# Softmax mixers tile by tile, and another order in the input stage of the first one: a two-block transformer kernel on one Trainium2 core

## The chip, the cores and the metric

The kernel runs on one core of a Trainium2 chip, as a single launch. The metric is device time in microseconds (us); lower is better. Engines are named as in the profile: PE (TensorE matmuls), PEld (its weight loads), ACT (ScalarE), DVE (VectorE), POOL (GpSimd) and SP (SyncE, which issues the weight loads). Each engine runs its own queue in program order, and queues meet only through semaphores.

## The reference

One sequence of 256 tokens with 1024 features goes through two programs, one after the other. The first (an mLSTM layer and a stick-breaking attention layer, each with a gather-based expert layer) takes the first two thirds of the time. The second program, which the change concerns, is two layers of this form:

```python
h = h + 0.5 * swiglu(rms_norm(h, g_ffn1[i]), ...)
h = h + mixer(rms_norm(h, g_mix[i]))          # layer 0: mla_mixer, layer 1: fox_mixer
h = h + 0.5 * swiglu(rms_norm(h, g_ffn2[i]), ...)
h = h + sigmoid(rms_norm(h, g_ple[i]) @ ple_w_gate[i]) * (p[i] @ ple_w_proj[i])

def mla_mixer(hn, ...):                       # 16 heads
    c_q, c_kv, k_pe = split(hn @ w_in, [512, 768])            # k_pe: 32 columns
    q = (rms_norm(c_q) @ w_uq).reshape(..., 16, 96)           # 64 + 32 rotated
    k_nope, v = split((rms_norm(c_kv) @ w_ukv).reshape(..., 16, 128), [64])
    q, k = rms_norm(q), rms_norm(concat(k_nope, k_pe))        # per head
    q, k = rope on the last 32 columns of each
    return block_causal_attention(q, k, v) @ w_o
```

`fox_mixer` projects q, k and v directly, norms q and k per head, and adds to each logit the difference of a cumulative sum of log forget gates. `block_causal_attention` is plain causal softmax over 256 keys; queries 0 to 127 see only the first 128 keys.

## The kernel before

The program is a list of stages; every engine walks through the list with its own code for each stage. Tokens are two tiles of 128 (`NT = 2`, `t` is 0 or 1). Products are made in three passes with split operands: each weight unit (512 KB, 128 x 1024 floats, in a ring of six) is copied by ACT into a high half (`upper_part`, `split_hi`, line 708), and DVE subtracts that from the weight to get the low half (`lower_part`, `split_lo`, line 722). PE waits for the low half (`lo_ready`) before it uses a unit; SP loads unit n + 6 when unit n has been used. Evictions of PSUM tiles are shared: ACT takes t = 0, DVE t = 1.

The stages that matter here follow each other: `linear` with `mla_w_in`; a `prep` stage that turns the two latents; `mla_in`; `attend`; `linear` with `mla_w_o`; and the feed-forward stage. In the second layer, `fox_in` and `attend` stand in the same place.

- **The prep of the latents.** PE turns 6 chunks, ACT and DVE evict them into high and low parts. After that ACT squares both latents and takes the roots (lines 1870 to 1876) and DVE inverts them (2591 to 2595); the factors scale the tiles that `mla_in` evicts.
- **mla_in.** 14 units: 0 to 3 keys (half units), 4 to 9 queries, 10 to 13 values. PE (1332) goes through them in that order, puts the turns of key tile 0 ahead of the values and those of key tile 1 behind them, then waits for `roped`, turns the queries, waits for all evictions and makes the first group of scores. ACT (2366) evicts, squares keys and queries, takes roots. DVE (3201) makes the rope tables and the rotated key part, evicts, sums squares, inverts the key roots (`key_roots`), sums and rotates the queries in three pieces (`query_heads`, line 3183 on: sums at 3150, multiplies at 3191, then 3197 and 3198), and evicts turned heads (`heads_taken`, 3143). POOL (`keys_scaled`, 910) waits for `key_roots`, multiplies both key tiles by the inverse roots in four instructions, and signals once.
- **attend.** 16 heads in four groups of four. For a group g, PE makes the scores of both query tiles (1698); DVE adds the mask and takes the row maximum with one instruction for each head and tile (`shifted`, 3288, then 3293); ACT takes the exponential with the row sum (`exps`, 2467); DVE inverts the sums (`factors`, 3304); POOL, or DVE for the last group, spreads each factor over an identity matrix (`factor_rows`, 646); PE multiplies the probabilities by it, which turns and scales them (`probs_turned`, 1730, three blocks of one PSUM bank for each group, two banks in turn); DVE copies each block to SBUF (`copied`, 3322); PE makes the values (1745); ACT and DVE evict them as high and low parts of the next stage's input (`heads_out`, 2476 and 3328). In `mla_in` group 0 is begun ahead (`begun=1`), in `fox_in` groups 0 and 1, with a block of value products of PE (line 1287) between them and groups 2 and 3.

The order of the work is written out by hand in each engine's function; a semaphore's expected values are counted for each stage in `own_counts`.

## Time and profile before

| | |
|---|---|
| median of 3 runs | 2871.26 us (2866.62 to 2871.89) |
| profiled execution | 2872.18 us, its span 2870.4 us |
| PE busy over the span | 1969.1 us (69%) |
| DVE, ACT, POOL busy | 1792.6, 881.3, 1032.2 us |
| mean granted TensorE clock | 0.854 |
| `mla_in` and the turns before it | 1988.8 to 2037.5 us |
| first attention | 2037.5 to 2073.6 us |
| second attention, from its first scores | 2576.5 to 2622.4 us |

Times in the rows are from the span's start. A granted clock of 1.00 is 2.4 GHz, 0.50 is 1.2 GHz. Busy time of an engine in a stretch says how much of it is left over; a row of the timeline ends with the idle time just before the instruction and what ended it. A line number is that of the instruction, which may be a helper's. A group of rows can run one into the other on one engine, as instructions are pipelined.

### The profile page before, as it was taken

The numbers are of one execution on the slowest core, as the hardware profiler recorded it, in microseconds if no ns is written. First come the engines' busy times: TensorE is split into PE (matmuls) and PEld (weight loads), VectorE is DVE, ScalarE is ACT, GpSimd is POOL, SyncE is SP. The second block draws the span as 40 slices with busy tenths as digits, with TensorE's granted clock in tenths as the row PEclk, the third lists the DMA queues.
The fourth block names the chain that finished last, engine by engine and source line by source line (L and its number), as shares of the span: only waits on it lengthen the run. The fifth ranks groups of instructions, "written<-read, shape, count | busy, mean of one in ns | idle before, by whom it ended". The sixth has DMA issues, their size and how long they took to land.

```text
span 2870.4 us, 31339 instructions
## 1 busy us (share of the span) xinstructions
PE 1969.1 (69%) x10230; PEld 1302.3 (45%) x10230; DVE 1792.6 (62%) x3391; ACT 881.3 (31%) x1420; POOL 1032.2 (36%) x1085
## 2 busy tenths in 40 slices
PE   7999500556338645367510256999899999999999
PEld 5557200112113211233100012888688888887887
DVE  3566999605890655961689501776766776765766
ACT  3434200001121010311000001556655565565555
POOL 1003477776565674665777674000100000000000
PEclk9999755788659778679855688999999999999999
DMA  8797999999999999999999997655255556543564
GB/s 316 237 334 241 361 409 409 409 409 409 409 409 409 408 399 409 400 365 409 409 409 409 409 409 299 186 187 179 69 178 186 182 177 186 182 154 99 185 186 149
DMA packets 237517, 860.00 MB, mean 300 GB/s; under 512 B 27326, under 2 KB 27812, under 8 KB 237148
## 3 DMA queue, kind: packets, MB, share of 16 engines
q0 software_dynamic: 147456, 536.94, 47.1%
q1 hardware_dynamic: 88028, 318.85, 32.7%
q10 hardware_dynamic: 1920, 2.82, 0.3%
q8 instruction: 57, 0.93, 0.1%
q14 instruction: 56, 0.46, 0.0%
HBM read 857.43 MB, written 1.05 MB: 299 GB/s over the span
## 4 chain that ended last, share of the span: by engine, by line
PE 44%; DMA 23%; DVE 14%; issue 9%; POOL 7%; ACT 2%; DVEq 0%; SPq 0%; ACTq 0%; POOLq 0%
PE ps L1767 11%; DMA sb_arena<-in_peer_v,sb_arena 11%; PE ps L1780 8%; DMA sb_arena<-in_peer_u,sb_arena 7%; DVE sb_arena L2986 7%; PE ps L1769 6%; POOL sb_arena L905 6%; PE ps L1024 5%; PE ps L1546 3%; PE ps L1287 2%; PE ps L1495 2%; DMA sb_mod<-in_peer_v,sb_arena 1%; DVE sb_kvmod L2986 1%; DVE sb_mod L2986 1%; PE ps L1137 1%
## 5 line engine op out<-in xcount | busy, mean ns | idle before, releaser
L722 DVE TENSOR_TENSOR sb_w_lo<-sb_w,sb_w_hi 128x1024 fp32r<-128x1024 f32 (+2 forms) x387 | 457.1, 1212 | 193.4 <-ACT sb_w_hi L708 192.9
L1767 PE MATMUL ps<-sb_xT,sb_w_hi 128*128 128x512 f32 x1408 | 500.6, 398 | 0.0
L2986 DVE CUSTOM_DVE_ANT_0 sb_arena<-sb_arena,ps 128x1024 f32<-128x1024 f32 x384 | 456.2, 1218 | 61.6 <-DMA sb_arena<-in_peer_u,sb_arena 52.7
L708 ACT ACTIVATE sb_w_hi<-sb_w 128x1024 fp32r<-128x1024 f32 (+2 forms) x397 | 399.4, 1040 | 176.2 <-DMA sb_w<-in_ffn 90.8
L905 POOL DMA_INDIRECT sb_arena<-in_peer_v,sb_arena x384 | 367.6, 957 | 168.1 <-issue 103.8
L905 POOL DMA_INDIRECT sb_arena<-in_peer_u,sb_arena x384 | 361.9, 942 | 176.7 <-DVE sb_arena L2986 91.1
L1769 PE MATMUL ps<-sb_xT,sb_w_lo 128*128 128x256 f32 x1408 | 395.0, 281 | 0.0
L1546 PE MATMUL ps<-sb_arena 128*32 128x512 f32 x1536 | 246.9, 771 | 197.8 <-DMA sb_arena<-in_peer_v,sb_arena 197.7
L1767 PEld LDWEIGHTS ps<-sb_xT,sb_w_hi 128*128 128x128 f32 x1408 | 264.5, 188 | 64.8 <-issue 0.5
L1769 PEld LDWEIGHTS ps<-sb_xT,sb_w_lo 128*128 128x128 f32 x1408 | 265.9, 189 | 3.1
L1546 PEld LDWEIGHTS ps<-sb_arena 128*32 128x32 f32 x1536 | 55.6, 125 | 384.3 <-issue 384.3
L1536 PE MATMUL ps<-sb_ident,sb_arena 128*128 128x128 f32 x4 | 1.9, 473 | 323.5 <-DVE sb_arena L2996 323.5
L1579 PE MATMUL ps<-sb_w,sb_w_hi_whole 128*128 128x512 f32 x384 | 181.6, 617 | 23.6 <-DMA sb_w<-in_sb_w_q 9.6
L1780 PE MATMUL ps<-sb_w_hi,sb_arena_r 128*128 128x512 f32 x672 | 194.8, 391 | 0.0
L916 POOL TENSOR_TENSOR sb_arena<-sb_arena,sb_rs 128x512 f32<-128x512 f32 (+1 forms) x4 | 6.9, 1740 | 489.5 <-DVEq L3156 489.5
L1536 PEld LDWEIGHTS ps<-sb_ident,sb_arena 128*128 128x128 f32 x4 | 0.7, 181 | 324.6 <-DVE sb_arena L2996 324.6
L1546 PE MATMUL ps<-sb_kvmod,sb_arena 128*32 128x512 f32 x256 | 93.9, 873 | 67.6 <-DMA sb_mod<-in_peer_v,sb_arena 64.8
L1579 PEld LDWEIGHTS ps<-sb_w,sb_w_hi_whole 128*128 128x128 f32 x384 | 71.5, 196 | 136.6 <-issue 97.0
L1780 PEld LDWEIGHTS ps<-sb_w_hi,sb_arena_r 128*128 128x128 f32 x672 | 120.1, 188 | 24.6
L1024 PE MATMUL ps<-sb_w_hi,sb_xT 128*128 128x512 f32 (+1 forms) x384 | 120.2, 390 | 2.7 <-DVE sb_xT L2583 2.7
L722 POOL TENSOR_TENSOR sb_w_lo<-sb_w,sb_w_hi 128x1024 fp32r<-128x1024 f32 x10 | 24.2, 2435 | 249.6 <-ACT sb_w_hi L708 249.6
L1780 PE MATMUL ps<-sb_w_lo,sb_arena_r 128*128 128x512 f32 x336 | 104.1, 391 | 0.0
(456 smaller groups left out, 3378.9 us busy)
## 6 DMA issues: line engine op xcount, KB each, us to landing
sb_w<-in_ffn SPq DMA_DIRECT2D x264, 512.0 KB, 3.5
sb_w<-in_ada_w SPq DMA_DIRECT2D x77, 512.0 KB, 6.5
sb_w<-in_peer_w_q SPq DMA_DIRECT2D x48, 512.0 KB, 8.1
sb_w<-in_kv_w SPq DMA_DIRECT2D x32, 512.0 KB, 8.7
sb_w<-in_fox_w_in SPq DMA_DIRECT2D x24, 512.0 KB, 3.2
sb_w<-in_ma_w_vo SPq DMA_DIRECT2D x16, 512.0 KB, 6.4
sb_w<-in_sb_w_q SPq DMA_DIRECT2D x16, 512.0 KB, 13.6
sb_w<-in_sb_w_out SPq DMA_DIRECT2D x16, 512.0 KB, 13.6
```

The source lines that it names most:

```text
L708: nc.scalar.activation(columns_of(st, q, WH[:, pos % RING, :]), columns_of(st, q, W[:, pos % RING, :]), ACT.Copy).then_inc(hi_ready, 1)
L722: e.tensor_tensor(lo, w, hi.bitcast(F32), ALU.subtract).then_inc(lo_ready, 1)
L905: pool.indirect_dma_start(row_at(r), None, d[("peer_v" if kind else "peer_u") + str(layer)], bass.IndirectOffsetOnAxis(ap=(LISTED if kind ...
L1024: ins = mm(PS[:, st["pairs"][q % PAIRS][t], 0:width], lhs(a, 2 * u + k, t), w[b][:, k, :], start=u + k + n == 0, stop=u == per - 1 and k = ...
L1287: ins = mm(PS[:, pair + t, :], XT[a][:, xt + 2 * u + k, t * P:(t + 1) * P], w[b][:, k, :], start=u + k + n == 0, stop=u == kc // 2 - 1 and ...
L1495: ins = mm(PS[:, QUERY_BANK[n], 0:S], w[c][:, k, b * P:(b + 1) * P], XT[a][:, 2 * u + k, :], start=u + k + m == 0, stop=u == 3 and k == 1 ...
L1546: ins = mm(PS[32 * g:32 * g + 32, c, :], WIDE[:, k, g, :], row_at(w * PSLOTS + TICK * k + g)[:, c * TW:(c + 1) * TW], start=k == 0, stop=k ...
L1579: ins = mm(PS[:, 5 + cols % 3, :], x[:, 2 * u + k, :], W[:, units % RING, k * TW:(k + 1) * TW], start=u + k == 0, stop=u == 3 and k == 1)
L1767: mm(PS[:, bank, :].rearrange("p (x s) -> p x s", x=2), w[0][:, k, :], XTB[:, k, :, :], start=k == 0, stop=k == KD - 1, skip_group_check=True)
L1769: ins = mm(PS[:, bank, 0:S], w[1][:, k, :], XT[0][:, k, :], start=False, stop=k == KD - 1, skip_group_check=True)
L1780: ins = mm(PS[:, 4 + 2 * t + half, :], f_hidden[x][:, f % 2, t * P:(t + 1) * P], w[c][:, half * TW:(half + 1) * TW], start=False, stop=Fal ...
L2986: v.tensor_tensor_reduce(out=x, in0=x, in1=PS[:, 0:2, :].rearrange("p a b -> p (a b)"), scale=1.0, scalar=0.0, op0=ALU.mult, op1=ALU.add, ...
```

## The change

Three things change.

1. **Order in mla_in.** The squares and roots of the latents leave the `prep` stage and become `roots(latent, 0)` and `roots(latent, 1)` on ACT and `factors_of(latent, m)` on DVE, called from inside `mla_in`. On ACT, splits 3 and 4 come ahead of the first root, split 5 behind it, splits 6 and 7 ahead of the squares of the keys, splits 8 and 9 ahead of the first squares of the queries. On DVE, splits 3 and 4 come first, the rope tables stand behind split 5, `key_roots` behind splits 8 and 9, splits 12 and 13 ahead of the second piece of query heads, and the eviction of key tile 0's turned heads ahead of the third. ACT waits for the two factors apart (`rs_ready` 1 and 2). Preps of the model's own x keep their squares and roots where they were.
2. **Key tiles signalled one by one.** `keys_scaled` increments `keys_ready` after each tile, and PE waits for tile 1 only before it turns that tile, in `mla_in` and `fox_in`.
3. **Attention by tile.** Scores of a group are made for tile 0 and then tile 1, each with its own signal; DVE masks and takes maxima by tile, ACT starts on a tile's exponentials by its own `max_ready`. PE turns the probabilities of group g + 1 before it makes the values of group g. DVE's order of reductions, factors, copies and evictions is written out anew, and the first three weight splits of the next stage go between the evictions on ACT and DVE instead of in one piece.

The number of instructions on the arrays stays, except for one more small multiply (3293) and drain for each group and tile.

```diff
@@ keys_scaled (POOL)
                     for lo, hi, x in source(t):
                         ins = pool.tensor_tensor(k(t)[:, :, lo:hi], x, root.to_broadcast([P, AH, hi - lo]), ALU.mult)
-                ins.then_inc(SEM["keys_ready"], 1)
+                    ins.then_inc(SEM["keys_ready"], 1)
@@ mla_in (PE); the same line in fox_in
                 half_heads(st, 12, 1, 4, free=5)
+                pe.wait_ge(SEM["keys_ready"], at(st, "keys_ready", 2))
                 heads_turned(st, 4, keys, MLA_D, (1,))
@@ scores (PE)
-                for h in range(HG):
-                    hh = g * HG + h
-                    for t, (bank, at_, n) in enumerate(((0, h * P, P), (1 + h // 2, (h % 2) * S, S))):
+                for t in range(NT):
+                    if g >= 2:
+
+                        pe.wait_ge(SEM["scores_taken"], at(st, "scores_taken", 2 * (g - 2) + t + 1))
+                    for h in range(HG):
+                        hh = g * HG + h
+                        bank, at_, n = ((0, h * P, P), (1 + h // 2, (h % 2) * S, S))[t]
...
-                ins.then_inc(SEM["scores_ready"], 1)
+                    ins.then_inc(SEM["scores_ready"], 1)
@@ attend (PE)
-                for g in range(AH // HG):
+                probs_turned(0)
+                for g in range(1, AH // HG):
                     probs_turned(g)
-                    values(g)
+                    values(g - 1)
+                values(AH // HG - 1)
@@ mla_in (ACT)
                 split_hi(act, st, 3)
-                act.wait_ge(SEM["rs_ready"], at(st, "rs_ready"))
+                split_hi(act, st, 4)
+                roots(latent, 0)
+                split_hi(act, st, 5)
+                act.wait_ge(SEM["rs_ready"], at(latent, "rs_ready", 1))
                 block_taken(st, 0, 0, nope(0), 2)
-                split_hi(act, st, 4)
-                split_hi(act, st, 5)
+                roots(latent, 1)
                 block_taken(st, 1, 0, nope(1), 2)
+                split_hi(act, st, 6)
+                split_hi(act, st, 7)
                 squares(st, 1, lambda t: H[:, t, :], lambda t: a_kn[:, t, :])
...
-                split_hi(act, st, 6)
-                split_hi(act, st, 7)
+                act.wait_ge(SEM["rs_ready"], at(latent, "rs_ready", 2))
                 block_taken(st, 2, 0, query(0), 1)
-                squared(0)
-
+                act.drain()
                 act.wait_ge(SEM["sum_ready"], at(st, "sum_ready", NT))
...
                 split_hi(act, st, 8)
                 split_hi(act, st, 9)
+                squared(0)
                 block_taken(st, 3, 0, query(1), 1)
@@ exps, attend (ACT)
-                act.wait_ge(SEM["max_ready"], at(st, "max_ready", g + 1))
                 for t in range(NT):
+                    act.wait_ge(SEM["max_ready"], at(st, "max_ready", 2 * g + t + 1))
...
-                ahead(st)
                 for g in range(AH // HG):
+                    if g < st["ahead"]["split_before"]:
+                        upper_part(act, st["ahead"], g)
                     heads_out(g)
@@ mla_in (DVE)
+                latent = STAGES[st["n"] - 1]
                 split_lo(dve, st, 3)
+                split_lo(dve, st, 4)
+                factors_of(latent, 0)
+                block_taken(st, 0, nope(0), 2, 1)
+                split_lo(dve, st, 5)
                 rope_tables()
                 roped_key(st)
-                block_taken(st, 0, nope(0), 2, 1)
-                split_lo(dve, st, 4)
-                split_lo(dve, st, 5)
                 block_taken(st, 1, nope(1), 2, 3)
+                factors_of(latent, 1)
                 split_lo(dve, st, 6)
                 split_lo(dve, st, 7)
...
                 block_taken(st, 2, query(0), 1, 5)
-                key_roots(st)
                 split_lo(dve, st, 8)
                 split_lo(dve, st, 9)
+                key_roots(st)
+                block_taken(st, 3, query(1), 1, 7)
                 query_heads(st, 0)
-                block_taken(st, 3, query(1), 1, 7)
                 split_lo(dve, st, 10)
                 split_lo(dve, st, 11)
-                query_heads(st, 1)
+                block_taken(st, 4, query(2), 1, 9)
                 split_lo(dve, st, 12)
                 split_lo(dve, st, 13)
-                block_taken(st, 4, query(2), 1, 9)
+                query_heads(st, 1)
+                heads_taken(st, 0, a_kT, MLA_D, 73, 4)
                 query_heads(st, 2).then_inc(SEM["roped"], 1)
                 dve.drain().then_inc(SEM["sum_ready"], 1)
-                heads_taken(st, 0, a_kT, MLA_D, 73, 4)
+                heads_taken(st, 4, a_kT, MLA_D, 73, 4)
                 block_taken(st, 5, a_v[:, 1, 0:TW], 2, 11)
-                heads_taken(st, 4, a_kT, MLA_D, 73, 4)
                 block_taken(st, 6, a_v[:, 1, TW:D], 2, 13)
                 heads_taken(st, 8, a_qT, MLA_D, 72)
@@ attend (DVE)
-                for g in range(st["begun"], AH // HG):
-                    shifted(st, g)
-                    if g >= 2:
-                        factors(g - 2)
-                copied(0)
-                factors(2)
-                copied(1)
-                factors(3)
+                if st["begun"] < 2:
+                    shifted(st, 1)
+                factors(0, 0)
+                factors(0, 1)
+                shifted(st, 2)
+                factors(1, 0)
+                shifted(st, 3)
+                factors(1, 1)
+                copied(0, 0)
+                copied(0, 1)
+                factors(2, 0)
+                copied(0, 2)
+                copied(1, 0)
+                factors(2, 1)
+                copied(1, 1)
+                copied(1, 2)
+                factors(3, 0)
+                copied(2, 0)
+                factors(3, 1)
+                copied(2, 1)
+                copied(2, 2)
                 lower_part(dve, nc.vector, st["ahead"], 0)
-                copied(2)
-                for g in range(2):
-                    heads_out(g)
-                copied(3)
-                for g in range(2, AH // HG):
-                    heads_out(g)
-                for q in range(1, st["ahead"]["split_before"]):
+                heads_out(0)
+                copied(3, 0)
+                copied(3, 1)
+                heads_out(1)
+                copied(3, 2)
+                lower_part(dve, nc.vector, st["ahead"], 1)
+                heads_out(2)
+                heads_out(3)
+                for q in range(2, st["ahead"]["split_before"]):
                     lower_part(dve, nc.vector, st["ahead"], q)
```

`shifted` becomes a loop over `shifted_tile(st, g, t)`, which waits for its tile's scores, reduces four heads, signals `scores_taken` and, after a drain, writes four scaled maxima. `factors(g, t)` and `copied(g, n)` are one tile and one block of what `factors(g)` and `copied(g)` did.

## Rows read from the trace of the kernel before

**Rows 1.** Windows: us, busy time and count of each engine, clock, DMA, GB/s

```profile
1988.80:2037.50 48.70, 40.52 (x244) 34.28 (x244) 39.71 (x80) 30.05 (x59) 7.82 (x4) 0.96 0.47 163
2037.50:2073.60 36.10, 29.34 (x224) 24.75 (x224) 23.22 (x95) 23.49 (x72) 6.20 (x6) 1.00 0.00 1
2576.50:2622.40 45.90, 40.44 (x272) 33.82 (x272) 23.61 (x95) 23.96 (x73) 6.11 (x6) 1.00 0.14 47
2622.40:2682.00 59.60, 59.08 (x301) 49.43 (x300) 41.18 (x54) 34.98 (x50) 0.00 (x0) 1.00 0.53 164
```

**Rows 2.** Waits in `mla_in`, 1988.8 to 2037.5: total us, times, longest

```profile
PE ps L1287 <- DVE sb_w_lo L722: 4.8, 3, 2.9
DVE sb_w_lo L722 <- ACT sb_w_hi L708: 3.8, 3, 2.9
```

**Rows 3.** Timeline of ACT at the start of `mla_in`: start, us, instruction

```profile
1991.56 0.41 ACT L1873 ACTIVATE sb_h<-sb_arena 128x256 f32<-128x256 f32 x1
...
1994.32 0.62 ACT L708 ACTIVATE sb_w_hi<-sb_w 128x512 fp32r<-128x512 f32 x1
```

**Rows 4.** Timeline of DVE in `mla_in`: splits, `key_roots`, first key eviction

```profile
1994.97 0.69 DVE L722 TENSOR_TENSOR sb_w_lo<-sb_w,sb_w_hi 128x512 fp32r<-128x512 f32 x1 [0.36 <-ACT sb_w_hi L708]
...
2003.80 2.36 DVE L722 TENSOR_TENSOR sb_w_lo<-sb_w,sb_w_hi 128x1024 fp32r<-128x1024 f32 x2 [2.86 <-ACT sb_w_hi L708]
...
2010.17 0.35 DVE L3155 RECIPROCAL sb_rs<-sb_rms 128x32 f32<-128x32 f32 x1 [1.09 <-ACT sb_rms L2390]
2011.12 4.49 DVE L722 TENSOR_TENSOR sb_w_lo<-sb_w,sb_w_hi 128x1024 fp32r<-128x1024 f32 x2 [0.59 <-ACT sb_w_hi L708]
...
2030.35 1.41 DVE L3143 TENSOR_SCALAR sb_arena<-ps,sb_gain_cols 96x512 f32<-96x512 f32 x2 [0.20 <-issue]
```

**Rows 5.** Timeline of PE in `mla_in`: unit 8, key turns, query turns, scores

```profile
2013.68 0.50 PE L1287 MATMUL ps<-sb_w_hi,sb_xT 128*128 128x512 f32 x1 [2.86 <-DVE sb_w_lo L722]
...
2020.91 1.91 PE L1323 MATMUL ps<-sb_ident,sb_arena 128*96 128x128 f32 x16
...
2031.15 5.47 PE L1323 MATMUL ps<-sb_ident,sb_arena 128*96 128x128 f32 x44 [1.46 <-DVE sb_arena L3143]
2037.55 10.77 PE L1707 MATMUL ps<-sb_arena 96*128 96x128 f32 x64 [0.93 <-DVE sb_arena L3143]
```

**Rows 6.** Windows within `mla_in`, behind the longest wait of PE

```profile
2015.00:2017.00 2.00, 2.00 (x6) 1.54 (x6) 2.00 (x4) 0.00 (x0) 2.00 (x1) 0.50 0.00 0
2017.00:2019.00 2.00, 2.00 (x8) 1.58 (x7) 2.00 (x4) 0.00 (x0) 1.46 (x2) 0.71 0.00 0
```

**Rows 7.** Timeline of DVE: maxima of the first attention's first group

```profile
2040.44 0.29 DVE L3288 CUSTOM_DVE_ANT_0 sb_arena<-ps,sb_causal 128x128 f32<-128x128 f32 x1 [2.78 <-PE ps L1707]
...
2040.66 0.42 DVE L3288 CUSTOM_DVE_ANT_0 sb_arena<-ps,sb_causal 128x256 f32<-128x256 f32 x1
...
2042.86 0.17 DVE L3293 SCALAR_TENSOR_TENSOR sb_small<-sb_small,sb_rs 128x8 f32<-128x8 f32 x1
```

**Rows 8.** Timeline of ACT: first exponential, and the splits behind the last

```profile
2043.07 0.49 ACT L2467 ACTIVATE sb_arena<-sb_arena,sb_small,sb_rs 128x128 f32<-128x128 f32 x1 [4.44 <-DVE sb_small L3293]
...
2061.75 2.95 ACT L708 ACTIVATE sb_w_hi<-sb_w 128x1024 fp32r<-128x1024 f32 x3
```

**Rows 9.** Timeline of PE, first attention: first values, next stage's first product

```profile
2055.18 1.52 PE L1745 MATMUL ps<-sb_kvmod,sb_mod 128*64 128x256 f32 x16 [0.78 <-DVE sb_kvmod L3322]
...
2073.64 0.50 PE L1024 MATMUL ps<-sb_w_hi,sb_xT 128*128 128x512 f32 x1
```

**Rows 10.** Timeline of PE, second attention: scores, turns, next stage's first product

```profile
2593.76 5.48 PE L1707 MATMUL ps<-sb_arena 65*128 65x128 f32 x32 [0.89 <-issue]
2600.48 3.37 PE L1730 MATMUL ps<-sb_mod,sb_arena 128*128 128x128 f32 x24 [1.25 <-POOL sb_mod L646]
...
2611.48 3.23 PE L1730 MATMUL ps<-sb_mod,sb_arena 128*128 128x128 f32 x24
...
2622.42 0.50 PE L1024 MATMUL ps<-sb_w_hi,sb_xT 128*128 128x512 f32 x1
```

More of the change, by code:

```diff
@@ L1372, in fox_in @@
                 block_of(st, 17, KD, 0, 4, free=3)
+                pe.wait_ge(SEM["keys_ready"], at(st, "keys_ready", 2))
                 heads_turned(st, 4, keys, FOX_D, (1,))
@@ L1869, in prep, with roots @@
                     ahead(st)
-                for p in st["parts"]:
-                    w, r = p["chunks"] * P, slice(2 * p["root"], 2 * p["root"] + 2)
-                    for t in range(NT):
-                        f(H[:, t, 0:w], p["src"](t), ACT.Square, accum_out=tok_sum[:, r.start + t:r.start + t + 1])
-                    act.drain()
-                    f(tok_rms[:, r], tok_sum[:, r], ACT.Sqrt, scale=1.0 / w, bias=eps[:, 0:1]
-                      ).then_inc(SEM["root_ready"], 1)
+                if st["of_x"]:
+                    roots(st, 0)
+            def roots(st, m):
+                p = st["parts"][m]
+                w, r = p["chunks"] * P, slice(2 * p["root"], 2 * p["root"] + 2)
+                for t in range(NT):
+                    f(H[:, t, 0:w], p["src"](t), ACT.Square, accum_out=tok_sum[:, r.start + t:r.start + t + 1])
+                act.drain()
+                f(tok_rms[:, r], tok_sum[:, r], ACT.Sqrt, scale=1.0 / w, bias=eps[:, 0:1]
+                  ).then_inc(SEM["root_ready"], 1)
             def roots_spread(st, bank):
@@ L2590, in prep @@
                     ahead(st)
-                for m, p in enumerate(st["parts"]):
-                    r = slice(2 * p["root"], 2 * p["root"] + 2)
-                    dve.wait_ge(SEM["root_ready"], at(st, "root_ready", m + 1))
-                    v.reciprocal(tok_rs[:, r], tok_rms[:, r]).then_inc(SEM["rs_ready"], 1)
-                dve.drain()
+                if not st["of_x"]:
+                    return
+                factors_of(st, 0)
                 if st["row"]:
@@ L2599, in prep, with factors_of @@
                     ins.then_inc(SEM["diag_ready"], 1)
+            def factors_of(st, m):
+                root = st["parts"][m]["root"]
+                r = slice(2 * root, 2 * root + 2)
+                dve.wait_ge(SEM["root_ready"], at(st, "root_ready", m + 1))
+                v.reciprocal(tok_rs[:, r], tok_rms[:, r]).then_inc(SEM["rs_ready"], 1)
+                dve.drain()
             def pool_split(st):
@@ L3296, in attend, with factors @@
             def attend(st):
[L3298 removed]
+                def factors(g, t):
                     sums_, _, rsum = soft_small(g)
[L3301 to L3311 removed]
```

66 lines of the change are left out of this document (32 added, 34 removed).

## Prediction

> **What bounds it now.** I first looked at busy shares by stage [rows 1]. The reader should see two kinds of stage. In the feed-forward stage after the second attention TensorE (PE) is busy 59.08 of 59.6 us: that stage cannot lose time to waits, and nothing in the diff touches it. In the first mixer's input stage (`mla_in`, 1988.8 to 2037.5) PE is busy 40.5 of 48.7 us, in the first attention 29.3 of 36.1, in the second 40.4 of 45.9. DMA carries nearly nothing in the attentions (share 0.00 and 0.14). So in these three stages queues wait for each other, and a wait removed there moves everything behind it forward, because what follows is PE-bound and its first weights are already in the ring.
>
> Next, the waits inside `mla_in` [rows 2]: PE waited 4.8 us in three pieces for a weight's low half from VectorE (DVE), the longest 2.9; DVE in turn waited 3.8 us for ScalarE's (ACT's) high halves. No DMA stands among these waits: the splits are late, not the weights. Then the three queues in time. ACT spends 1991.56 to 1994.32 on squares and roots before its first split [rows 3]; DVE's first split therefore starts at 1994.97, and DVE later idles 2.86, 1.09 and 0.59 us [rows 4]. From 1994.97 DVE is the stage's long pole: it ends the last piece of rotated query heads (`query_heads(2)`, semaphore `roped`) and starts evicting the turned keys at 2030.35 [rows 4]; PE waits for those evictions and starts the scores at 2037.55 [rows 5].
>
> **Part 1, mla_in: splits ahead of roots, tables and squares.** The instructions stay the same in number; the change moves them in ACT's and DVE's queues. I follow DVE.
>
> Start: ACT's split of unit 3 moves from 1994.32 to the end of the chunk evictions, 1991.56 [rows 3], so DVE's first split comes about 2.7 us earlier. The roots it jumps over now come after split 4; their first consumer is the eviction of the first key tile (`block_taken(0)`), whose products end well before. I cost that at nothing; the cover is PE's own third and fourth key unit. If the root were late, PE's block at unit 4 would start late, as it does now.
>
> Idle: DVE's 2.86 us wait comes from ACT standing in squares and in a wait for DVE's eviction while splits 6 and 7 lie behind; now splits 6 and 7 precede the squares and this wait goes. The 1.09 us in front of `key_roots` and the 0.59 behind it go, since splits 8 and 9 now fill that place. What is late next: splits 8 and 9 on ACT still stand behind the key sums (`sum_ready`, from DVE), so I leave 1.2 us of idle. Of 2.86 + 1.09 + 0.59 = 4.54 that saves 3.3. Two added waits stand here: ACT's for `rs_ready` 2 (ahead of `block_taken(2)`, with splits 8 to 13 queued behind it) and its drain. DVE makes that factor before its splits 6 and 7, so it is there first: nothing.
>
> Order: two key evictions (`heads_taken(0, …)`) move ahead of `query_heads(2)`, and one value eviction behind the other keys. From 2030.35 to 2037.55 DVE does ten evictions [rows 4, 5]; now eight stand after `roped`, and the two stand before it on the same queue. Sum zero.
>
> PE: with the splits there, the waits of 4.8 us [rows 2] go, and so does a stretch at the lower clock: behind the 2.86 us wait at 2013.68 [rows 5] the granted clock was 0.50 (the 1.2 GHz level) and then 0.71 of the 2.4 GHz level [rows 6], 2 × 0.50 + 2 × 0.29 = 1.6 us lost. PE would reach the turned keys near 2014 instead of 2020.91. This is no gain by itself: PE then waits for `roped`. It is the reason why signalling the keys tile by tile matters, as PE now comes to them while POOL is still scaling the second tile. The added PE wait (`keys_ready` 2) stands behind the four value units; only the second tile's turns are behind it. In `fox_in` PE is dense up to the key turns, so there the finer signal is worth nothing.
>
> Contention: POOL's four key multiplies (7.82 us [rows 1]) ran beside DVE's splits 8 and 9, which took 4.49 us; the two units before them, alone, took 2.36 [rows 4]. The new order puts the rope multiplies of the first query piece and splits 10 and 11 beside POOL instead. I take the same loss again. Bounds: 2.1 us less (nothing collides), or POOL's whole 7.82 in place of 2.13, that is 5.7 us more.
>
> Sum for part 1: 2.7 + 3.3 = 6.0 us; scores start near 2031.5.
>
> The Trainium skill, SBUF — State Buffer, "Who interferes with whom", says that a VectorE instruction with two SBUF inputs and a GpSimd instruction that reads SBUF contend for one exclusively locked port, the second to issue being blocked entirely. The split rows agree in direction (4.49 against 2.36), and by that rule alone the upper bound just given would be the likelier one, which is the first rival below.
>
> **Part 2, attention tile by tile.** First exponentials: now PE makes all scores of a group with both tiles mixed, DVE can begin only at 2040.44, and ACT begins at 2043.07 [rows 7, 8], 5.5 us after the scores began. With tile 0 first, half of the score instructions (the narrow ones) come first; DVE begins at most 1.35 us after the scores (half of 10.77 / 4), does four 0.29 us reductions, and ACT begins about 2.8 us after. It costs one more small multiply of 0.17 us per group [rows 7] and a drain that I estimate at as much, 8 × 0.34 = 2.7 us of DVE over both stages. ACT then runs its four groups at (2061.75 − 2043.07) / 4 = 4.67 us each [rows 8], and a group's maxima take DVE at most 4 × (0.29 + 0.42) + 0.68 = 3.5 [rows 7], so ACT is fed, although DVE's reductions of group 2 now stand behind a wait for the exponentials of group 0.
>
> The tail is what counts. Now DVE waits for the last exponentials before it copies group 2's turned probabilities, and PE does turns and values of one group in strict turn, each value block behind a 0.78 us wait for a copy [rows 9]. The change lets PE turn group g + 1 before the values of group g, and DVE takes copies between factors. PE work after the scores is 4 × 3.23 + 4 × 1.52 = 19.0 us (three turn blocks of a group 3.23 [rows 10], values 1.52 [rows 9]). I walked the hand-offs copy by copy (each turn block needs the copy of the block two before it): with the copy at 0.7 (inside the 0.78) and the turn at 3.23 / 3 = 1.1 us PE waits once behind the scores (1.1 us in the first attention, 0.65 in the second, where DVE is still reducing group 3), and not again. The last exponentials end some 9 us before PE's end, so ACT is off the path; the weight splits that now stand between ACT's evictions end before their units are wanted.
>
> First attention: scores 10.77 [rows 5] + 1.1 + 19.0 + 0.3 of hand-offs = 31.2 us from first score to first product of the next stage; now 2037.55 to 2073.64 [rows 5, 9] is 36.1. Gain 4.9. Second: two groups of scores 5.48 + 0.65 + 19.0 + 0.2 = 25.3 us from 2593.76; now to 2622.42 [rows 10] 28.7. Gain 3.3 (the factors no longer stand behind the reductions of group 2, worth the 1.25 us wait for POOL [rows 10], and four waits of 0.78 go, less the 0.85 just added: 3.5 by that count). Bounds for both: nothing (the hand-offs move but PE still waits as much), or 1.75 us more (that one wait goes too).
>
> **Sum.** 6.0 + 4.9 + 3.3 = 14.2 us. The profiled execution took 2872.18 us (span 2870.4), 0.9 above the median of 2871.26; so 2858.0 against it, and 2857.1 for the median.
>
> **Rivals.**
> *POOL on DVE's path.* All of POOL's 7.82 us fall on DVE: the gain drops by 5.7 to 8.5, 2862.8. For it: 4.49 against 2.36. Against it: among the DVE work now beside POOL are sums and an eviction from PSUM, which do not read two SBUF operands.
> *The attentions don't change.* If DVE's many waits in a fixed order make PE wait as often as now, only part 1 is left: 2871.26 − 6.0 = 2865.3. For it: every copy is still one queue behind reductions and factors. Against it: PE's waits of 0.78 end at a copy that now has a whole turn's time to be made.
> *Part 1 is lost, the attentions gain.* ACT's splits 8 and 9 come no sooner, because the key sums now stand behind two splits on DVE: 2871.26 − 8.2 = 2863.1.
> *Slower: the clock falls.* PE now has one wait of some 2 us for `roped`, and then turns that arrive one per eviction. In `mla_in` a wait of 2.86 us was followed by 0.50 [rows 5, 6]. If the clock falls in front of the scores and stays low, all 31 us of scores, turns and values go at half speed. It decides from 20 us of such work (14.2 gained + 5.7): two thirds of the stage; then 2877. Against it: the 1.46 us wait at 2031.15 [rows 5] with equally thin turns behind it left the next stage at 1.00 [rows 1], and the low windows of before span 4 us [rows 6].
>
> **Chances.** Forecast 0.66; POOL 0.12; attentions unchanged 0.10; part 1 lost 0.07; clock 0.05. The range: below, the two open bounds (2.1 + 1.75) and the spread of the runs take it to 2851; above, to 2865, which takes in the first and third rival and part of the second. This kernel's measurement tells 0.2% (5.7 us) from no change, so faster means under 2865.5: 0.66 + 0.12 + 0.07 + half of 0.10 = 0.90; within 0.06; slower 0.04.
>
> **What would show it.** Right: no wait over 1 us of PE for a low half in `mla_in`, granted clock 1.00 there, `roped` near 2025.7 and scores near 2031.5; first exponentials about 2.8 us after the first score; PE's turns and values nearly without gaps; next stages beginning some 11 and then 14 us earlier, with the feed-forward stages unchanged in length. Wrong: DVE's splits 10 and 11 or rope multiplies doubled beside POOL over more than 4 us (first rival), PE waits of 0.7 us and more for copies in each group (second), a granted clock under 1.00 after 2023 (fourth), or a stage outside these three that changes its length.

## The result, and the profile after

| | before | changed |
|---|---|---|
| median, four runs each | 2871.05 us (2866.62 to 2871.89) | 2853.57 us (2852.10 to 2855.02) |
| ratio | | 0.9941 (0.9929 to 0.9953) |
| profiled execution, its span | 2872.18, 2870.4 us | 2855.02, 2853.2 us |

The change gains 17.5 us; 14.2 were forecast, and the time lies in the range of 2851 to 2865. A later repetition gave 2852.64 against 2870.45.

Where it came from is read from PE's timeline. Columns: start, busy us, line, operation, output and inputs, count, and the idle time before with its releaser. First one row of the kernel before that stands in no group, PE's turns of the latents:

```profile
1988.83 1.06 PE L1071 MATMUL ps<-sb_ident,sb_arena 128*128 128x128 f32 x8 [0.82 <-DVE sb_arena L2631]
```

Then PE of the changed kernel: the same turns, key tile 0, the first value unit, the query turns, and the first attention as far as the next stage's first product. `DVEq` as a releaser is DVE's queue itself, here the drain that signals `roped`.

```profile
1988.01 1.07 PE L1071 MATMUL ps<-sb_ident,sb_arena 128*128 128x128 f32 x8 [0.82 <-DVE sb_arena L2652]
...
2012.27 1.91 PE L1323 MATMUL ps<-sb_ident,sb_arena 128*96 128x128 f32 x16
2014.91 0.39 PE L1308 MATMUL ps<-sb_w_hi,sb_xT 128*128 128x256 f32 x1 [0.73 <-DVE sb_w_lo L722]
...
2024.95 0.64 PE L1323 MATMUL ps<-sb_ident,sb_arena 128*96 128x128 f32 x4 [2.27 <-DVEq L3220]
...
2030.95 10.72 PE L1710 MATMUL ps<-sb_arena 96*128 96x128 f32 x64 [0.93 <-DVE sb_arena L3164]
2041.51 1.95 PE L1733 MATMUL ps<-sb_mod,sb_arena 128*128 128x128 f32 x16
2044.85 4.03 PE L1733 MATMUL ps<-sb_mod,sb_arena 128*128 128x128 f32 x32 [1.39 <-DVE sb_kvmod L3347]
2048.80 1.52 PE L1748 MATMUL ps<-sb_kvmod,sb_mod 128*64 128x256 f32 x16
2050.26 3.23 PE L1733 MATMUL ps<-sb_mod,sb_arena 128*128 128x128 f32 x24
...
2059.38 1.47 PE L1748 MATMUL ps<-sb_arena,sb_mod 128*64 128x256 f32 x16
2060.78 0.50 PE L1024 MATMUL ps<-sb_w_hi,sb_xT 128*128 128x512 f32 x1
```

And its second attention, from the scores of groups 2 and 3 on:

```profile
2580.94 5.48 PE L1710 MATMUL ps<-sb_arena 65*128 65x128 f32 x32 [0.89 <-issue]
2586.26 1.95 PE L1733 MATMUL ps<-sb_mod,sb_arena 128*128 128x128 f32 x16
2589.22 4.03 PE L1733 MATMUL ps<-sb_mod,sb_arena 128*128 128x128 f32 x32 [1.02 <-DVE sb_kvmod L3347]
...
2605.15 0.50 PE L1024 MATMUL ps<-sb_w_hi,sb_xT 128*128 128x512 f32 x1
```

Each stage is the difference of two starts. Latent turns to first scores: 48.72 us before, 2030.95 − 1988.01 = 42.94 now, **5.78 gained**. First scores to the next stage's first product: 36.09 before [rows 5, 9], 29.83 now, **6.26 gained**. The second attention from its second lot of scores: 28.66 before [rows 10], 24.21 now, **4.45 gained**. The sum is 16.49. Another 0.82 lies ahead of the latent turns, outside the change, and the rest is equal within 0.1: the spans differ by 17.2. The reader should see in the fences that PE now stops once behind the scores of each attention (1.39 and 1.02 us), and that its values stand without a wait, where [rows 9] shows 0.78 before them.

The windows of the changed kernel answer to [rows 1], with one more behind the 2.27 us wait: stretch, its length, busy time and count of PE, PEld, DVE, ACT and POOL, granted clock, DMA share, GB/s.

```profile
1988.00:2031.00 43.00, 37.67 (x245) 33.13 (x245) 39.61 (x80) 30.17 (x59) 6.06 (x4) 1.00 0.55 185
2024.90:2026.90 2.00, 1.67 (x14) 1.42 (x15) 1.83 (x3) 0.69 (x1) 0.00 (x0) 1.00 0.05 18
2031.00:2060.80 29.80, 28.31 (x225) 24.82 (x225) 24.41 (x100) 23.50 (x72) 6.21 (x6) 1.00 0.01 2
2605.20:2664.90 59.70, 59.18 (x302) 49.58 (x301) 40.38 (x54) 35.23 (x50) 0.00 (x0) 1.00 0.55 164
```

DVE is busy for 39.61 of 43.0 us, as much as before in a stage that is 5.8 us shorter: the stage lost idle time only. That is the time in which DVE waited for ACT. The feed-forward stage behind the second attention kept its length (last row, PE busy for 59.18 of 59.7 us). From the view of DVE's waits in this stage (total us, times, longest), two rows of before that stand in no group, and the only wait for a split, square or root that is left in the changed kernel:

```profile
DVE sb_tok_rs L2594 <- ACT sb_tok_rms L1875: 2.1, 2, 1.4
DVE sb_rs L3155 <- ACT sb_rms L2390: 1.1, 1, 1.1
```

```profile
DVE sb_w_lo L722 <- ACT sb_w_hi L708: 1.1, 2, 0.9
```

### The profile page after: what moved, and what is told of

Its sections match the earlier page's. It is cut to its first block, busy times and chain, and to the rows that moved or that the text cites. A ratio compares the mean times of both kernels' runs of the same rounds, so it can differ in the third digit from the quotient of the medians.

```text
span 2853.2 us, 31360 instructions
## 1 busy us (share of the span) xinstructions
PE 1975.0 (69%) x10230; PEld 1302.8 (46%) x10230; DVE 1794.9 (63%) x3399; ACT 882.0 (31%) x1420; POOL 1035.5 (36%) x1085
## 4 chain that ended last, share of the span: by engine, by line
PE 46%; DMA 23%; DVE 14%; issue 8%; POOL 7%; ACT 1%; DVEq 0%; SPq 0%; ACTq 0%; POOLq 0%
PE ps L1772 12%; DMA sb_arena<-in_peer_v,sb_arena 11%; DMA sb_arena<-in_peer_u,sb_arena 8%; PE ps L1785 8%; DVE sb_arena L3007 7%; PE ps L1774 6%; POOL sb_arena L905 5%; PE ps L1024 5%; PE ps L1548 3%; PE ps L1287 3%; PE ps L1497 2%; DMA sb_mod<-in_peer_v,sb_arena 1%; PE ps L1581 1%; DVE sb_kvmod L3007 1%; DVE sb_mod L3007 1%
## 5 line engine op out<-in xcount | busy, mean ns | idle before, releaser
L1548 PE MATMUL ps<-sb_arena 128*32 128x512 f32 x1536 | 257.6, 802 | 206.6 <-DMA sb_arena<-in_peer_v,sb_arena 206.6
```

The lines of the kernel that those rows point to most:

```text
L1548: ins = mm(PS[32 * g:32 * g + 32, c, :], WIDE[:, k, g, :], row_at(w * PSLOTS + TICK * k + g)[:, c * TW:(c + 1) * TW], start=k == 0, stop=k ...
```

## The experiments

All kernels' stages, read in the same way. "Scores 1" is the time from the first to the second lot of scores of the second attention.

| kernel | input stage | attention 1 | scores 1 | attention 2 | median us |
|---|---|---|---|---|---|
| before | 48.72 | 36.09 | 17.27 | 28.66 | 2870 to 2871 |
| changed | 42.94 | 29.83 | 17.25 | 24.21 | 2853.57 |
| changed_again | 42.93 | 29.82 | 17.26 | 24.21 | 2852.64 |
| order_only | 42.93 | 36.92 | 17.25 | 29.67 | 2863.75 |
| attention_only | 48.71 | 29.83 | 17.25 | 24.21 | 2859.17 |
| one_key_signal | 42.93 | 29.82 | 17.25 | 24.22 | 2849.66 |
| short_keys | 40.04 | 29.83 | 22.16 | 24.21 | 2850.52 |
| values_in_turn | 42.93 | 33.65 | 17.27 | 31.73 | 2861.14 |
| whole_groups | 43.22 | 34.36 | 22.17 | 25.32 | 2864.66 |
| lighter_dve | 41.21 | 29.82 | 17.27 | 24.22 | 2854.43 |
| lighter_again | 41.21 | 29.82 | 17.26 | 24.21 | 2851.19 |
| splits_first | 42.44 | 29.82 | 17.25 | 24.22 | 2853.77 |

The point at which the input stage starts lies outside the change and stood anywhere from 1981.31 to 1990.39 in these executions. Medians that differ by 4 us or less are therefore not told apart here, while a stage repeats to 0.02 us as long as the clock is at 1.00. Verdicts on a few us rest on the stages.

### The two halves apart

`order_only` is part 1 of the change alone, without the finer key signal; `attention_only` is part 3 alone.

```diff
@@ order_only, against the kernel before: only mla_in (ACT, DVE) and the roots that move into it
                 split_lo(dve, st, 3)
+                split_lo(dve, st, 4)
+                factors_of(latent, 0)
...
@@ attention_only, against the kernel before: only scores, exps, shifted, factors, copied, attend
-                    probs_turned(g)
-                    values(g)
+                    probs_turned(g)
+                    values(g - 1)
```

> The kernel before with the new order in the first mixer's input stage alone; keys are signalled once, both attentions are as before. Theory (VectorE's queue sets this stage): from the stage's first latent turn (1988.8 before) to its first scores the stage shortens by about 5.8 us, as in the changed kernel, the attentions keep 36.1 and 28.7 us, and the run ends 5.8 us below the kernel before, ratio near 0.998. Rival (the parts need each other: without the finer key signal PE waits for POOL's second tile at its key turns and the stage loses that again): the stage gains 4.5 us or less.

> The kernel before with the new attention alone; the input stage and the key signal are as before. Theory (each attention's gain stands by itself): the input stage keeps 48.7 us, the first attention falls from 36.1 to about 29.9 us and the second from 28.7 to about 24.3, together 10.7 us, ratio near 0.9963. Rival (the attentions gain only because the input stage hands over earlier and in a better state): under 8 us in both attentions together.

Measured: ratios to before 0.9975 (0.9964 to 0.9986) and 0.9960 (0.9948 to 0.9972), so 6.4 and 11.0 us, together 17.4 of the 17.5. By stages, `order_only` has the whole gain of the input stage (5.79) and none of the attentions', `attention_only` exactly the reverse (6.26 and 4.45). The halves add up; nothing that one wins is given back by the other, and both rivals fall. In the profiled execution of `order_only` the attentions came out 0.8 and 1.0 us longer than before. The rows of its first attention show which instructions: the first values at 2.83 and the turns behind them at 3.37, where the kernel before has 1.52 and 3.16, behind two waits of PE. In the second, the first turns took 4.39 instead of 3.37, and the granted clock from 2592 to 2614 was 0.93.

### The finer key signal

```diff
@@ one_key_signal, against the changed kernel
-                    ins.then_inc(SEM["keys_ready"], 1)
+                ins.then_inc(SEM["keys_ready"], 1)
```

PE's wait for tile 1 goes too.

> The changed kernel with the keys signalled once again, after both tiles. In the changed kernel PE begins the key turns at 2012.0, POOL ends the first tile at 2010.1 and the second at 2013.1. Theory: PE's key turns start 1.1 us later, but PE waits 2.3 us for the rotated queries afterwards, so the scores start at the same distance from the stage's start (42.9 us) and the time is that of the changed kernel within 0.3 us. Rival (the finer signal is worth what PE waits): 1.1 us longer.

The stage is 42.93 us, the same as with the signal. PE of this kernel at the first key turns, and then at the query turns:

```profile
2008.30 1.95 PE L1323 MATMUL ps<-sb_ident,sb_arena 128*96 128x128 f32 x16 [0.75 <-POOL sb_arena L916]
...
2020.05 0.64 PE L1323 MATMUL ps<-sb_ident,sb_arena 128*96 128x128 f32 x4 [2.27 <-DVEq L3218]
```

PE does wait for POOL, 0.75 us, but it waits 2.27 us later on for DVE's rotated queries in either kernel, and those do not come sooner. From the first attention's end to the second one's first scores, a stretch that holds the second layer's key turns, the two kernels are within 0.2 us of each other. Part 2 of the change is worth nothing in this order.

### POOL beside the rope multiplies

`short_keys` lets POOL scale one of the sixteen heads in `mla_in`; the scaling of the other fifteen is left out.

```diff
@@ short_keys, against the changed kernel (keys_scaled, mla_in only)
-    ins = pool.tensor_tensor(k(t)[:, :, lo:hi], x, root.to_broadcast([P, AH, hi - lo]), ALU.mult)
+    ins = pool.tensor_tensor(k(t)[:, 0:1, lo:hi], x[:, 0:1, :], root[:, 0:1, :].to_broadcast([P, 1, hi - lo]), ALU.mult)
```

> The changed kernel in which POOL scales only one head of the sixteen in the first mixer's keys; the other heads' keys stay unscaled, so that part of the computation is left out. It takes POOL's four multiplies (6.0 us) away from beside VectorE. In the changed kernel VectorE's four rope multiplies beside them take 4.36 us on the chain, and 0.94 alone. Theory (VectorE's queue sets the stage and the collision is paid in full): the four fall to about 1.0 us and the scores start 3.4 us earlier, 39.5 us after the stage's start, and the run is 3.4 us below the changed kernel. Rival (PE or ACT sets the stage once VectorE is faster): the multiplies fall but the scores start less than 2 us earlier. The Trainium skill, SBUF - State Buffer, section Who interferes with whom, states an exclusive lock between such pairs; with POOL's work gone it would give the first number.

DVE of the changed kernel, the four rope multiplies of the first query piece and of the second, and POOL's four multiplies at that time:

```profile
2008.88 4.44 DVE L3212 TENSOR_TENSOR sb_arena<-sb_arena,sb_groups_sum 128x160 f32<-128x160 f32 x4
...
2018.36 1.02 DVE L3212 TENSOR_TENSOR sb_arena<-sb_arena,sb_groups_sum 128x160 f32<-128x160 f32 x4
```

```profile
2007.08 1.91 POOL L916 TENSOR_TENSOR sb_arena<-sb_mod,sb_rs 128x1024 f32<-128x1024 f32 x1 [245.73 <-DVEq L3177]
2008.95 1.16 POOL L916 TENSOR_TENSOR sb_arena<-sb_arena,sb_rs 128x512 f32<-128x512 f32 x1
2010.07 1.99 POOL L916 TENSOR_TENSOR sb_arena<-sb_mod,sb_rs 128x1024 f32<-128x1024 f32 x1
2012.01 1.13 POOL L916 TENSOR_TENSOR sb_arena<-sb_arena,sb_rs 128x512 f32<-128x512 f32 x1
```

DVE of `short_keys`, the same first piece, and an eviction behind it:

```profile
2002.16 1.02 DVE L3215 TENSOR_TENSOR sb_arena<-sb_arena,sb_groups_sum 128x160 f32<-128x160 f32 x4
...
2005.77 0.75 DVE L3160 TENSOR_SCALAR sb_arena<-ps,sb_tok_rs 128x512 f32<-128x512 f32 x1 [0.45 <-PE ps L1290]
```

The first piece takes 4.44 us beside POOL and 1.02 without it; it ends at 2013.32, just behind POOL's last instruction at 2013.14. So POOL costs DVE 3.4 us here, and 2.90 of it reach the stage's end (42.94 to 40.04). That lies between the theory's 3.4 and the rival's 2: DVE, now earlier, waits 0.45 us for a query product of PE. The median is 3.05 us below the changed kernel's (2850.52), but `one_key_signal`, with the stages of the changed kernel, came to 2849.66, so the times show nothing here. In the profiled execution 4.9 us were lost again at "scores 1", where the granted clock fell; that is taken up at the end.

### PE's order, and tile by tile, each undone

```diff
@@ values_in_turn, against the changed kernel (attend, PE)
-                probs_turned(0)
-                for g in range(1, AH // HG):
+                for g in range(AH // HG):
                     probs_turned(g)
-                    values(g - 1)
-                values(AH // HG - 1)
+                    values(g)
@@ whole_groups, against the changed kernel (scores, PE; exps, ACT)
-                for t in range(NT):
...
-                    for h in range(HG):
...
+                for h in range(HG):
...
+                    for t, (bank, at_, n) in enumerate(((0, h * P, P), (1 + h // 2, (h % 2) * S, S))):
...
-                    ins.then_inc(SEM["scores_ready"], 1)
+                ins.then_inc(SEM["scores_ready"], 2)
...
-                    act.wait_ge(SEM["max_ready"], at(st, "max_ready", 2 * g + t + 1))
+                    act.wait_ge(SEM["max_ready"], at(st, "max_ready", 2 * g + 2))
```

> The changed kernel, except that PE makes the values of a group right behind the turns of the same group, as before the change, and not one group later. Theory (half of the attentions' gain is PE's order): with the values next in line PE again waits for DVE's copy of the turned group just before each of them, 0.78 us a time [as in rows 9], three to four times in each attention, and the 1.39 and 1.02 us that PE waits there now stay or shrink. The first attention, from its first score to the next product, goes from 29.9 to about 32.5 us, the second from 24.3 to about 26.8; the whole to about 2858 to 2859.5 us, if the clock holds. Rival (early scores and exponentials alone carry the gain, the copy is ready in time anyway): both attentions within 0.5 us of now, the whole within 1 us of 2853.

> The changed kernel, except that PE mixes the scores of both tiles of a group in one go with one signal behind them, and ACT waits for the maxima of both tiles, as before the change; the values stay one group behind. Theory (PE's order carries more than half of the attentions' gain): the first exponentials start some 5.5 us behind the first score and not 2.4, the first turns come back to a wait of 1 to 1.5 us, none of the 0.78 us waits come back; each attention loses 0.8 to 1.5 us, the whole 1.5 to 3 us (about 2854.5 to 2856.5 us). Rival (tile by tile is the gain): both attentions go back to about 35 and 27.5 us, the whole loses some 6 us or more.

PE's waits behind the scores of the first attention, by line and releaser: total us, times, longest. First the changed kernel, then `values_in_turn`, then `whole_groups`:

```profile
PE ps L1733 <- DVE sb_kvmod L3347: 1.4, 1, 1.4
```

```profile
PE ps L1748 <- DVE sb_kvmod L3345: 1.6, 2, 0.8
PE ps L1748 <- DVE sb_arena L3345: 1.6, 2, 0.8
PE ps L1733 <- DVE sb_kvmod L3345: 1.4, 1, 1.4
```

```profile
PE ps L1732 <- DVE sb_kvmod L3346: 4.1, 1, 4.1
```

**values_in_turn**: the four waits of 0.8 us come back, 3.2 us; the first attention is 3.82 longer, more than the 2.6 expected. The other 0.6 is no idle time in the profile: an unstopped PE starts its next instruction 0.07 to 0.17 us ahead of the end that the profile gives the one before (the turns at 2041.51 start 0.16 us before the scores' 2030.95 + 10.72), and at a stop this is lost. Without the waits the turns and values of the stage take 18.5 us here and 17.9 in the changed kernel. The second attention got the four waits (3.2 instead of 1.02) and a fallen clock besides, 0.67 and 0.58 over its first 14 us, so its 31.73 is no clean measure, nor is the time, 7.6 us above the changed kernel's. The rival (within 1 us) falls.

**whole_groups**: theory and rival hold in one attention each. In the second attention the theory holds: PE's wait grows from 1.02 to 2.12, the stage by 1.11. In the first the stage comes near the rival's 35 us: the one wait grows to 4.07 and not by 1 to 1.5, the turns behind it took 5.44 us in place of 4.03, and the scores 0.4 more. The median is 11.1 us above the changed kernel's, where 1.5 to 3 were expected; of the 10.8 us that the stages of the profiled execution add up to, 4.9 are the fallen clock at "scores 1". The windows of `whole_groups` across that wait:

```profile
2044.60:2050.60 6.00, 1.96 (x17) 1.76 (x16) 5.62 (x36) 5.79 (x23) 2.36 (x3) 1.00 0.01 3
2050.60:2056.00 5.40, 5.37 (x33) 5.28 (x33) 2.73 (x6) 5.09 (x19) 2.50 (x3) 0.68 0.01 3
```

PE idles while DVE (5.62 of 6.0) and ACT (5.79) are full; the copy for which PE waits stands on DVE's queue behind the reductions and factors. Behind the wait the clock is 0.68. The first exponential comes at 2039.38, 5.8 us after the first score, against 2033.36 and 2.4 in the changed kernel. So in the first attention PE's order is worth 3.8 us and the early tile 2.7 for the wait alone, in the second the early tile 1.1. Without it, PE's order merely moves several short waits into one long one. DVE's new order of copies and factors, and the new place of the weight splits, were not undone by themselves; what they are worth alone is not shown.

### A version with less on DVE

```diff
@@ lighter_dve, against the changed kernel (mla_in; query_sums is query_heads' first loop, for piece 2 just ahead of it; ACT takes the two evictions)
                 block_taken(st, 3, query(1), 1, 7)
+                query_sums(st, 0)
+                query_sums(st, 1)
                 query_heads(st, 0)
...
-                block_taken(st, 5, a_v[:, 1, 0:TW], 2, 11)
-                block_taken(st, 6, a_v[:, 1, TW:D], 2, 13)
@@ splits_first, against lighter_dve
-                query_heads(st, 0)
                 split_lo(dve, st, 10)
                 split_lo(dve, st, 11)
+                query_heads(st, 0)
```

> The changed kernel with two pieces of DVE's work in the first attention's input moved: the two value evictions of the second token tile (0.70 us each) go to ACT, and the squares' sums of the second query piece stand ahead of the first piece's rope multiplies, so that POOL's key scaling is partly over when these multiplies start. Theory (DVE's chain from the first query piece to the last rope sets the stage's end, and POOL holds it up by 3.4 us): the two evictions leave that chain (1.4 us at most), the four multiplies take less than 4.4 us because the two 0.64 us sums run beside POOL instead; the stage from PE's latent turns to the first scores goes from 42.9 to about 40.8 us, the whole to about 2850 to 2852 us. Rival (PE's own work sets the end, DVE only appears last): the stage keeps 42.9 us within 0.4.

> The kernel of the run lighter_dve once more, unaltered, timed on the same chip as the changed kernel. Theory (1.7 us less in the stage is 1.7 us less at the end, the earlier times were spread by what lies outside): stage 41.2 us again, and over many runs a median 1 to 3 us under that of the changed kernel. Rival (what is won in the stage is given back behind it): the medians agree within 1 us and a stage behind it is longer.

> The changed kernel once more, unaltered, beside the next two. Theory (the three stages the diff touches repeat to a tenth of a us, what differs between executions lies outside them or in the clock): input stage 42.9 us, first attention 29.8, second 24.2 in the new profile too, where the granted clock is 1.00; the start of the stage may stand anywhere from 1981 to 1991. Rival (the clock of the scores in front of the second attention is a matter of the kernel's order): the stretch from the first to the second lot of those scores keeps 17.2 us, and a stretch of 22 us is seen only in kernels with another order.

> The kernel of the run lighter_dve, with splits 10 and 11 on DVE ahead of the rope multiplies of the first query piece, so that POOL's key scaling has these splits beside it instead of most of the multiplies. Theory (any DVE instruction with two operands in SBUF stands behind a whole POOL instruction, whichever it is): the two splits (0.69 us each alone) take 2.5 to 3.5 us beside POOL, the multiplies 1 to 2, the loss stays at 2 to 3 us and the stage at 41.2 us within 0.5. Rival (the multiplies lose because there are four short ones in a row, the splits do not): splits 1.3 to 1.5 us, multiplies near 1.0 to 1.6, and the stage goes to about 39.2 us, the whole 2 us below lighter_dve.

`lighter_dve` shortens the stage by 1.73 us, in both of its profiles; 2.1 were expected. The multiplies take 3.61 (loss 2.6 instead of 3.4); `roped` comes 0.85 us sooner and the way from there to the scores is 0.88 shorter. The rival (PE's own work sets the end) falls.

```profile
2012.00 3.61 DVE L3220 TENSOR_TENSOR sb_arena<-sb_arena,sb_groups_sum 128x160 f32<-128x160 f32 x4
```

Over all, `lighter_again` is 1.45 us below `changed_again` on the same chip, with runs that overlap (2847.96 to 2853.82 and 2848.88 to 2854.41), and the first timing had it 0.9 above the changed kernel's. A stage that is 1.7 us shorter is shown; a faster kernel is not. `changed_again` repeats the changed kernel's stages to 0.01 us and keeps 17.26 at "scores 1".

`splits_first` on DVE, sums, splits and multiplies beside POOL, and POOL's last instruction:

```profile
2008.95 0.64 DVE L3175 TENSOR_REDUCE sb_ss<-sb_mod 128x5 f32<-128x480 f32 x1
2009.51 3.87 DVE L722 TENSOR_TENSOR sb_w_lo<-sb_w,sb_w_hi 128x512 fp32r<-128x512 f32 x2
2013.30 1.02 DVE L3220 TENSOR_TENSOR sb_arena<-sb_arena,sb_groups_sum 128x160 f32<-128x160 f32 x4
```

```profile
2011.33 1.50 POOL L916 TENSOR_TENSOR sb_arena<-sb_arena,sb_rs 128x512 f32<-128x512 f32 x1
```

Now the splits pay: 3.87 instead of the 1.29 that they take alone, and the multiplies are back at 1.02. The loss is 2.6 us as in `lighter_dve`: it goes to whichever instructions with two SBUF operands stand there, as the theory had it, and the sums beside POOL keep their 0.64. The stage nevertheless grew by 1.2 against `lighter_dve`. DVE was as early as there (it starts on the turned keys 36.21 us after the latent turns in both); PE was not. Its query turns, and the windows there:

```profile
2023.62 5.42 PE L1323 MATMUL ps<-sb_ident,sb_arena 128*96 128x128 f32 x32 [2.18 <-DVEq L3228]
```

```profile
2023.00:2025.00 2.00, 1.38 (x7) 1.05 (x8) 1.79 (x6) 0.29 (x1) 0.00 (x0) 0.68 0.17 70
2025.00:2027.00 2.00, 2.00 (x11) 1.92 (x10) 0.89 (x2) 0.88 (x2) 0.00 (x0) 0.50 0.04 8
```

Behind a wait of 2.18 us the clock fell to the lower level, the 32 turns took 5.42 us, and DVE, which evicts them, now waited for PE (0.53 and 0.91 us).

## Why the prediction was right, step by step

- **Part 1, start and idle: right, 5.78 for 6.0.** DVE's waits for ACT were 7.0 us before: 3.8 for high halves [rows 2], 1.1 for the key roots, 2.1 for the roots of the latents. Now 1.1 is left (1.2 were forecast). The first split starts 2.75 us earlier against the latent turns (2.7 forecast), and the idle time from there on fell by 3.4 (3.3 forecast). That makes 6.2; half a microsecond of it goes to DVE's factors of the latents, which the sum left at nothing and which now stand behind the first split (0.26 and 0.25 us from their starts to the next instruction). PE's waits for low halves fell from 5.1 (4.8 of them in [rows 2]) to 0.7. DVE of the changed kernel, its first split and the two factors:

```profile
1991.40 0.69 DVE L722 TENSOR_TENSOR sb_w_lo<-sb_w,sb_w_hi 128x512 fp32r<-128x512 f32 x1
...
1993.51 0.17 DVE L2619 RECIPROCAL sb_tok_rs<-sb_tok_rms 128x2 f32<-128x2 f32 x1
...
1997.95 0.16 DVE L2619 RECIPROCAL sb_tok_rs<-sb_tok_rms 128x2 f32<-128x2 f32 x1
```

- **Part 1, contention: the sum held, the reading was incomplete.** "I take the same loss again" priced splits 8 and 9 (4.49 − 2.36 = 2.13) and missed that the rope multiplies behind them, still beside POOL, also lost 1.43 us (2.45 for 1.02). On DVE's timeline of the kernel before, the first piece's multiplies and the second's:

```profile
2016.66 2.45 DVE L3191 TENSOR_TENSOR sb_arena<-sb_arena,sb_groups_sum 128x160 f32<-128x160 f32 x4
...
2022.96 1.02 DVE L3191 TENSOR_TENSOR sb_arena<-sb_arena,sb_groups_sum 128x160 f32<-128x160 f32 x4
```

  The loss before was 3.56, the loss now is 3.42, so the term is zero, as taken. By the prediction's own count (2.13 before) the new loss would have cost 1.3 us; that it cost nothing was luck. The sign named for the first rival (multiplies doubled over more than 4 us) did appear, at 4.44 us, and did not mean what was written: a loss must be set against all that was lost before. The Trainium skill, SBUF — State Buffer, "Who interferes with whom", has issue order decide which of the two is blocked, and lets DVE instructions with one SBUF input go free outside the two-port modes; the trace agrees: the sums keep 0.64 us beside POOL, short multiplies wait for whole POOL instructions while POOL keeps its pace (6.06 us in all), and beside the longer splits of before POOL was held up as well (7.82 us, [rows 1]).
- **Part 2, the key signal: wrong in its reason, free in the sum.** The prediction called it what lets PE come to the keys early; `one_key_signal` shows that this is hidden under the wait for `roped`.
- **Part 3, first attention: right in mechanism, 6.26 for 4.9.** The mis-sized term is PE's work behind the scores, 19.0 us: it added busy times, 3.23 and 1.52, while start to start a group's turns take 3.16 and its values 1.45, and less where turns follow turns (3.95 for the 32 at 2044.85) or values follow values (1.35 at the end). From 2041.51 to 2060.78 there are 19.27 us, 1.39 of them a wait, so the work is 17.9. The forecast had 1.1 too much; the 0.3 for hand-offs and 0.2 of the scores (10.56 start to start) were not there either, and the wait was 0.3 longer than the 1.1 walked out. Sum: 1.3 us.
- **Part 3, second attention: the same term, 4.45 for 3.3.** 2586.26 to 2605.15 is 18.89, the wait 1.02 (0.65 forecast), the work 17.9.
- **First exponentials**: 2.4 us after the first score, forecast 2.8. `whole_groups` confirms that the early tile matters where all four groups are in a row, and less where two were begun ahead.
- **The clock, the fourth rival.** It did not come about in the two profiled executions of the changed kernel: 1.00 in the window behind the 2.27 us wait and through the scores. Its mechanism is real nevertheless: `splits_first` shows it at the predicted place, behind a wait of the same size. The clock was low there for some 3 to 4 us, and the stage grew by 1.2. In `whole_groups` it came at that place too, in the changed kernel's own input stage and behind the same wait of 2.27 us: PE's query turns took 5.36 us, but the stage only 0.3 more (43.22), as DVE had value evictions to do meanwhile, which `splits_first` leaves to ACT. The turns behind that kernel's wait in the first attention are a third case.

```profile
2027.32 5.36 PE L1323 MATMUL ps<-sb_ident,sb_arena 128*96 128x128 f32 x32 [2.27 <-DVEq L3219]
```

  The price in the prediction, a fall that lasts for the whole of scores, turns and values, was seen in no run.
- **The other rivals.** Attentions unchanged: refuted by `attention_only`. Part 1 lost: refuted by `order_only`. POOL's whole time on DVE: the loss stayed as it was, 3.4 us beside 6.06 of POOL.

## What to carry to other kernels

When a producer and a consumer hand blocks back and forth, let the consumer do another block's work before it needs the copy, and let the producer's chain start with the narrow tile; the first alone leaves PE one long wait, the second alone several short ones. Price PE's work by distances between starts, and a contention by what all instructions beside it lose, in the old order as in the new. A signal made finer pays only if no later wait covers what it frees.

## What the runs showed of the hardware

The granted clock is not a function of the waits that these profiles show. Behind PE's wait for `roped` the changed kernel kept 1.00 after 2.27 us, `whole_groups` fell to 0.50 after the same 2.27, and `splits_first` after 2.18. The clearest case is the first lot of scores in the second attention. PE of the changed kernel, and of `short_keys`, whose instructions there are the same:

```profile
2561.28 1.52 PE L1323 MATMUL ps<-sb_ident,sb_arena 128*65 128x128 f32 x12 [0.95 <-DVE sb_arena L3164]
2563.69 5.48 PE L1710 MATMUL ps<-sb_arena 65*128 65x128 f32 x32 [0.89 <-ACT sb_arena L2364]
```

```profile
2551.73 1.52 PE L1326 MATMUL ps<-sb_ident,sb_arena 128*65 128x128 f32 x12 [0.95 <-DVE sb_arena L3167]
2554.15 8.07 PE L1713 MATMUL ps<-sb_arena 65*128 65x128 f32 x32 [0.89 <-ACT sb_arena L2367]
```

The waits in front are equal to 0.01 us, the scores take 5.48 and 8.07; a window over the latter (2554 to 2563) has a granted clock of 0.65, and the stretch to the second lot grows from 17.25 to 22.16 us. This happened in 2 of 12 profiled executions (`short_keys`, `whole_groups`), and a similar fall one lot later in `values_in_turn`. What decides it was not tried and stays open. The two kernels that were profiled twice kept 1.00 there both times, so it isn't shown either whether the fall belongs to the execution or to something earlier in the kernel. It is 5 us of spread that an edit of a few us has to be read around.
